# A fourth set in seven products for the second column pair of the first down projection

**Profile.** How to read it: one execution, slowest core, us unless ns; L and a number is a source line. 1 busy time by engine, 2 the same in 40 slices (tenths; PEclk the granted TensorE clock), 3 DMA queues, 4 the chain that set the end, 5 groups by cost and what they waited for, 6 DMA issues and landing times.

```text
span 1650.8 us, 19818 instructions
## 1 busy us (share of the span) xinstructions
PE 1639.5 (99%) x7456; PEld 1350.1 (82%) x7456; DVE 1432.3 (87%) x1604; ACT 1139.5 (69%) x1598; POOL 129.7 (8%) x164
## 2 busy tenths in 40 slices
PE   9999999999999999999999999999999999999998
PEld 8888888888888888888777888888888888888887
DVE  7889999999999899777676868999999999888867
ACT  6677777777767755556665566777777776676654
POOL 1100000000000000002011000000000000000000
PEclk9999999999999999999999999999999999999999
DMA  8578888888887877755434557888888888887883
GB/s 296 187 214 254 270 259 259 259 260 258 260 259 220 251 268 213 259 178 187 146 128 153 179 181 202 254 256 257 257 259 261 258 260 258 284 241 243 230 259 143
DMA packets 179063, 384.67 MB, mean 233 GB/s; under 512 B 7316, under 2 KB 7444, under 8 KB 178840
## 3 DMA queue, kind: packets, MB, share of 16 engines
q1 hardware_dynamic: 162832, 324.67, 56.5%
q0 software_dynamic: 15840, 57.68, 18.3%
q10 hardware_dynamic: 296, 1.06, 0.2%
HBM read 323.61 MB, written 2.10 MB: 197 GB/s over the span
## 4 chain that ended last, share of the span: by engine, by line
PE 95%; DVE 3%; ACT 1%; DMA 1%; issue 0%; SPq 0%; ACTq 0%
PE acc L1798 9%; PE acc L1799 9%; PE acc L1800 9%; PE acc L1811 8%; PE acc L1812 8%; PE acc L1813 8%; PE acc L1675 6%; PE acc L1676 6%; PE acc L1677 6%; PE acc L1905 6%; PE acc L1903 6%; PE acc L1904 6%; PE acc L1888 3%; PE acc L1890 3%; PE acc L1889 3%; DVE xT_f L1117 1%
## 5 line engine op out<-in xcount | busy, mean ns | idle before, releaser
L1268 DVE TENSOR_TENSOR w_lo<-raw,w_hi 128x1024 fp32r<-128x1024 f32 x440 | 524.8, 1217 | 36.5 <-ACT w_hi L792 30.1
L792 ACT ACTIVATE w_hi<-raw 128x1024 fp32r<-128x1024 f32 x440 | 459.6, 1059 | 134.2 <-PE acc L1800 75.9
L850 ACT ACTIVATE w_hi<-raw 128x1024 fp32r<-128x1024 f32 x221 | 234.0, 1061 | 158.1 <-PE acc L1905 118.4
L1440 DVE TENSOR_TENSOR w_lo<-raw,w_hi 128x1024 fp32r<-128x1024 f32 x221 | 266.3, 1221 | 61.5 <-ACT w_hi L850 55.3
L1798 PE MATMUL acc<-w_hi,xT_hi 128*128 128x512 f32 x640 | 249.0, 389 | 0.0
L1799 PE MATMUL acc<-w_lo,xT_hi 128*128 128x512 f32 x640 | 249.0, 389 | 0.0
L1800 PE MATMUL acc<-w_hi,xT_lo 128*128 128x512 f32 x640 | 249.0, 389 | 0.0
L1903 PE MATMUL acc<-w_hi,hT_hi 128*128 128x512 f32 x456 | 177.5, 389 | 0.1
L1904 PE MATMUL acc<-w_lo,hT_hi 128*128 128x512 f32 x456 | 177.4, 389 | 0.0
L1905 PE MATMUL acc<-w_hi,hT_lo 128*128 128x512 f32 x456 | 177.4, 389 | 0.0
L1800 PEld LDWEIGHTS acc<-w_hi,xT_lo 128*128 128x128 f32 x640 | 120.1, 188 | 25.1
(11 more groups left out here) (205 smaller groups left out, 2805.1 us busy)
## 6 DMA issues: line engine op xcount, KB each, us to landing
raw<-w_gate_in SPq DMA_DIRECT2D x88, 1024.0 KB, 7.1
raw<-w_up_in SPq DMA_DIRECT2D x88, 1024.0 KB, 5.3
raw<-w_down_in SPq DMA_DIRECT2D x88, 1024.0 KB, 6.4
raw<-raw POOLq DMA_DIRECT2D x110, 512.0 KB, 5.2
raw<-w_q_in SPq DMA_DIRECT2D x16, 1024.0 KB, 5.1
raw<-w_o_in SPq DMA_DIRECT2D x16, 1024.0 KB, 5.1
raw<-w_kv_in SPq DMA_DIRECT2D x4, 1024.0 KB, 6.7
raw<-pool_w_in SPq DMA_DIRECT2D x3, 1024.0 KB, 14.2
```

Source lines behind the costliest of these rows:

```text
L792: nc.scalar.activation(w_hi[:, (before + n) % RING, :], raw[:, slot, off:off + 2 * C], ACT.Copy).then_inc(hi_ready, 1)
L1268: nc.vector.tensor_tensor(w_lo[:, w, :], weight_half(unit), w_hi[:, w, :].bitcast(F32), ALU.subtract).then_inc(unit_ready, 1)
L1440: nc.vector.tensor_tensor(w_lo[:, LAP_DOWN[l].ring(n), :], src, w_hi[:, LAP_DOWN[l].ring(n), :].bitcast(F32), ALU.subtract).then_inc(unit_ ...
```

**Timings so far.**

| | us |
|---|---|
| time, median of 3 (lowest to highest) | 1652.49 (1652.38 to 1652.59) |
| profiled execution, its time / its span | 1652.57 / 1650.8 |
| busy over the span: PE / DVE / ACT | 1639.5 / 1432.3 / 1139.5 |
| first down product, busy from 497.7 to 520: PE / DVE | 22.30 / 21.76 |
| the same from 580 to 600, from 600 to 620, from 620 to 640, DVE | 19.66, 19.26, 19.73 |
| the same from 660 to 680, from 680 to 700, from 700 to 720, DVE | 14.76, 15.81, 17.62 |
| one rounding on ACT (L850) | 1.061 |
| `pair_common`, its four steps on DVE (L1401+L1403, L1406+L1408, L1411, L1415) | 1.37, 1.38, 1.22, 1.22 |
| one T2 or T4 weight sum on DVE (L1448, L1452) | 1.22 |

**Task.**

```python
def swiglu(x, wg, wu, wd):
    return (jax.nn.silu(x @ wg) * (x @ wu)) @ wd

def reference(x, ...):
    h = x
    for layer in range(DEPTH):          # 2
        ...                             # layer 0: pooling mixer, layer 1: attention
        h = h + swiglu(rmsnorm(h, ffn_norm[layer]), w_gate[layer], w_up[layer], w_down[layer])
    return rmsnorm(h, final_norm)
```

**Modification.** The second pair of the first down product gets a fourth set. The plain units of that pair fall from 32 to 28, and its units grow from 53 to 56; those of the first pair stay 56 in another order. The points at which the activation sums, the last quads and the turn of block 1 are done move. `D_TILE[0]`, not in the diff, is `[None, 8, 12, 4, 0]`: the fourth set lives in tiles 4 to 7, where block 1 is turned to.

```diff
-DOWN_SETS = [(4, 3), (4, 4)]
+DOWN_SETS = [(4, 4), (4, 4)]
-DOWN_ORDER = [('a000b00t000acu1wb1tvcubwav11001100cat0ucb0wtvuvw11111111',
-               '00a0000bc00taubvc0t01u1vwba1cw001tu1wv000101111111111'),
+DOWN_ORDER = [('ba00b00c00a00t1uvw1t00cuwvb1a10c0a1t1buvc1t1uvwv10101111',
+               '0a0bca0t0ubvwt00ucvwabc1100actb00vuwt0uwv101001111111111'),
...
         def down_turn(b):
             if b == 0:
                 return whole_after(0, 0) + 1
-            first = whole_after(0, 1) + 1
+            first = DOWN[0].last_sum[1] + 4
             return first if b == 1 else max(whole_after(0, 2) + 1, first + 4)

-        SET_AT = [[4, 11, 29, 34], [2, 16, 19, 39]]
-        UP_AT = [2, 3]
-        QUAD_AT = [4, 16]
-        LAST_AT = [27, 35]
+        SET_AT = [[2, 5, 14, 31], [2, 16, 19, 39]]
+        UP_AT = [7, 3]
+        QUAD_AT = [12, 16]
+        LAST_AT = [29, 35]
```

More of the change, by code:

```diff
@@ L115 @@
 HALF = {"B11": 0, "B21": 2 * C, "T1": 0, "T2": 0, "T3": 0, "T4": 2 * C, "B22": 2 * C}
-DOWN_SETS = [(4, 3), (4, 4)]
-DOWN_ORDER = [('a000b00t000acu1wb1tvcubwav11001100cat0ucb0wtvuvw11111111',
-               '00a0000bc00taubvc0t01u1vwba1cw001tu1wv000101111111111'),
+DOWN_SETS = [(4, 4), (4, 4)]
+DOWN_ORDER = [('ba00b00c00a00t1uvw1t00cuwvb1a10c0a1t1buvc1t1uwvw10101111',
+               '0a0bca0t0ubvwt00ucvwabc1100actb00vuwt0uwv101001111111111'),
               ('0a01b1t00uwvca0001b0c01t0avuc1wbt111uw110ac0b00t1vuwv111',
```

**Predicted.** TensorE was taken to set the pace where the change acts. Its terms, -1.36 (matmuls) - 0.46 (gaps) + 2.9 (waits at the end) + 0.5 (first turn) = +1.6 us, gave 1654.1 us, range 1651.2 to 1656.0.

**Outcome.** The kernel needs nearly the same time, 0.22% more.

The changed kernel takes 1656.50 us (median of 14 runs, 1656.10 to 1658.04) against 1652.76 us for the kernel before on the same chips (1652.38 to 1654.00): a ratio of 1.0022 with a 95% interval of 1.0015 to 1.0029, 3.7 us slower. The profiled execution took 1656.52 us with a span of 1654.7 us. In the diff above the new first string of `DOWN_ORDER` is misprinted in three letters near its end: it ends in `buvc1t1uwvw10101111`.

What follows compares the result with a forecast made beforehand.

Steps and rivals of the forecast that it cites:

- The end of the stage: Last units of the stage: VectorE, up to 8.5 us behind, outruns what the buffers hide; roughly 2.9 us of TensorE waits.
- The four crowded units: Where block 1's turn meets the second pair's closing: VectorE needs 4.3 us per unit against 2.72, falling 6.3 us behind.
- the ring: Four buffers between VectorE and TensorE: hide about three units less one ACT and one VectorE pass, 5.7 us.
- The saving: Second pair: four plain units (48 matmuls) become seven short ones (42), taking 1.36 us off TensorE's path.
- the old kernel's two short gaps: TensorE gaps in the stage before the change, about 0.23 us each, the first at 627.38; at best 0.46 us won.
- The wait between the pairs: Where the first turn meets the short units of the second pair: 0.5 us of waiting added.
- the term of the first turn: The 0.5 us added where the first turn meets the second pair's short units.
- the case that the prediction called the strongest to the other side: VectorE enters the tail with more lead, stacked turns cost nothing, the six matmuls show in full: 1651.1 us.

**Why the direction was right and the size wrong.**

- **The main cause.** The change saves six matmuls, 1.4 us, and brings 4.9 us more waiting of TensorE for VectorE's splits (5.6 us against 0.7), inside one stage, which grew from 238.8 to 242.5 us. 3.0 of them stand at the stage's end, where the turn of one block of columns and the closing of the last column pair fall on the same four units; 1.5 at the start of the second column pair, behind the turn of the other block; 1.1 in the first pair. With the work of both turns taken away and the fourth set left in, the stage took 237.7 us, below the old kernel's 238.8: of the 5.6 us only the 1.0 us of the first pair was left then. The seven products by themselves are not what costs in the second pair, the turns of finished columns between them are.
- **The end of the stage: right, with a little luck in the size.** The prediction counted VectorE's work unit by unit against 2.72 us of TensorE per unit and gave 2.9 us of waits; 3.0 us came, and they vanished when the fourth set got another home, so that the block could be turned 21 units earlier. The forced place of that turn is the cause: the set's sums lie in the tiles that the turn writes. The four crowded units cost VectorE 4.2 us each (4.3 forecast) and put it 6.0 us behind (6.3). By the last wait it was 8.1 us behind (8.5 forecast), 1.2 of them the addition of a block's plain products, which the prediction did not name. Its lead at the start was 5.1 us, where the prediction gave the ring 5.7. The two differences nearly cancel, so the closeness of 2.9 is in part luck (and 8.5 - 5.7 is 2.8).
- **The saving: right.** 1.36 us was forecast, 1.4 measured with the turns away, and the old kernel's two short gaps, 0.7 us with the slower matmuls behind them (0.46 had been counted), went.
- **The wait between the pairs: wrong in size.** The 0.5 us forecast where the first turn meets the short units measured 1.47. The 0.5 was added without a working, and the count took the weights as landed. Here VectorE, late through the turn, gave a slot of raw weights free at 628.14, five short units (6.8 us of TensorE) before the unit that needs its next load; the load took 8.86 us, and rounding and splitting 2.3 more. With that turn moved away this wait was gone although the accumulating transfers stayed. But two things changed at once: the slot was free earlier, by 1.5 us with that turn moved and by 0.6 us with the work of both turns taken away, and the load itself took 7.0 us in both, against 8.05 to 8.9 in the four kernels whose turn of block 0 stands where the change has it. How the turn comes to lengthen the load is not shown. Loads from the SP queue and the accumulating ones of GpSimd overlapped there; the load at unit 20 took 6.3 to 6.7 us in four of the kernels. The Trainium skill, "DMA: Bandwidth & Descriptors", section "Issuing engines are not separate DMA queues", says that transfers from different engines interleave on the same 16 DMA engines; the trace agrees, with 55.7% of them busy for the one queue and 28.8% for the other in the 9.2 us around this load.
- **The first pair: missed altogether.** The diff reorders the first pair too, and the prediction put nothing in its sum for it. The new order has a load that is needed three units (5.4 us of TensorE) after its slot is free, with a weight sum and the 2.9 us of activation sums ahead of the freeing split: 1.13 us of waiting. With the old order of the first pair put back there was none. (The kernel as a whole was no faster for it, 1658.5 us: that order left the slot of the next stage's first weights in use until the last unit, and the late load and the lower clock behind it cost 4.3 us.) Which of the two, load or sums, holds it up is not separate: with the sums moved five units on, the split came 1.6 us earlier, and 0.65 us of waiting stayed since the sums then stood before the unit itself.
- **The sum.** The steps that failed are the term of the first turn, put at 0.5 us, and the reordered first pair, put at nothing. Forecast: 1.36 + 0.46 won, 2.9 + 0.5 lost, 1.6 us slower, 1654.1. Measured in the trace: 1.4 + 0.7 won, 3.0 + 1.5 + 1.1 lost, 3.5 us of the stage's 3.7; 0.1 us is spread over the other matmuls. The missed 2.1 us are these two waits (1.5 and 1.1 us measured), and they put the time, 1656.5, 0.5 us above the range of 1651.2 to 1656.0. That range was narrow at the other end too: the case that the prediction called the strongest to the other side, 1651.1, lay outside it.
- **What moving the turns showed.** Block 1 turned 21 units earlier: 3.0 us of waits gone, 2.3 new ones, so 0.7 us won; the stage of the traced execution was 2.0 us shorter because two loads ahead of the moved turn took 0.4 and 0.8 us less. The median time, 1656.3 us, hardly differs from 1656.5. Block 0 turned 19 units later: 1.5 us gone, 5.2 new ones. Both, with the activation sums moved as well: 1661.5 us. A turn of a block adds 1.75 us to each of four units; on a plain unit of 2.72 us VectorE then needs 3.0 and loses little, on a short one of 1.36 us it loses 1.6 at once. VectorE, 88% busy over the 240 us (212.1 us), has its free time in the wrong units.

**What to carry to other kernels.**

When an algorithm saves matmuls by splitting work into more and smaller units, count the helper engine's work unit by unit against each unit's length, with the depth of the ring as the only credit, and do it for every unit that the change reorders, not only for those it adds. Count loads in the same way: the time from the moment a slot is free to the unit that reads its next content must hold a transfer under traffic plus the passes behind it (here up to 8.9 + 2.3 us). A side job tied to a buffer that the new work now uses (here the turn that had to wait for the fourth set's home) can cost more than the saving.

**What the runs showed of the hardware.**

- With the first pair's order put back, a wait of 2.4 us of TensorE behind work at full pace was followed, 1 us after it had ended, by the lower clock level (0.52 granted from 734.2 to 737.6): matmuls of 512 columns started 0.43 us apart in place of 0.227 for 3.4 us, and cost 1.6 us on top of the wait. The waits of up to 1.7 us in the other kernels had none of this, the granted clock stayed at 1.00. The Trainium skill, "TensorE: Matmul & The Clock Gate", section "Wait — 56ns, not 53.3ns?", gives 426.7 ns for N = 512 at 1.2 GHz; the trace agrees with its 0.43 us. For 2.4 GHz it gives 215.7 ns, where these chains of float32 parts with a weight load for every matmul run at 227 ns; the measurement decides.
- The first matmul behind each wait started 0.31 to 0.34 us ahead of the next in place of 0.227, so that every gap costs 0.1 us more than its length.
- The same load in the same place took 8.86 us in one execution and 8.05 in the kernel with block 1 turned earlier, which differs behind it and in where two sets of sums lie, and the wait behind it 1.47 and 0.67 us: with so little distance, a difference in a load's length goes straight into the time.
